# Page numbers loaded into SyncE's registers with no comparison against the cache's size

**Trace summary.** How to read it: one execution, slowest core, us unless ns; L and a number is a source line. 1 busy time by engine, 2 the same in 40 slices (tenths; PEclk the granted TensorE clock), 3 DMA queues, 4 the chain that set the end, 5 groups by cost and what they waited for, 6 DMA issues and landing times. The chain is left out here.

```text
span 1973.3 us, 32744 instructions
## 1 busy us (share of the span) xinstructions
PE 1802.8 (91%) x12023; PEld 1578.6 (80%) x12023; DVE 992.2 (50%) x1934; ACT 634.6 (32%) x1373; POOL 466.3 (24%) x438
## 2 busy tenths in 40 slices
PE   5999999899999678887769879999999999899998
PEld 4878787778888534654558679999999999899998
DVE  4746161688888435344335445444454445443443
ACT  4524221566666322323221111111111110444543
POOL 1412131221111332222001021111111110544543
PEclk8999999899999879999769889999999999899999
DMA  4325224232220178988614121111111110221220
GB/s 158 117 96 162 81 80 144 72 114 90 76 76 12 44 264 279 290 291 290 191 39 164 51 58 53 44 43 43 43 43 43 43 43 29 82 75 58 74 74 23
DMA packets 158312, 199.78 MB, mean 101 GB/s; under 512 B 15921, under 2 KB 104130, under 8 KB 158082
## 3 DMA queue, kind: packets, MB, share of 16 engines
q1 hardware_dynamic: 146578, 178.82, 28.2%
q10 hardware_dynamic: 8736, 10.55, 1.6%
q0 software_dynamic: 2896, 9.05, 1.4%
HBM read 163.25 MB, written 39.27 MB: 103 GB/s over the span
## 5 line engine op out<-in xcount | busy, mean ns | idle before, releaser
L2903 PE MATMUL up_bank<-normed_lo,gate_up_hi 128*128 128x384 f32 (+1 forms) x1056 | 346.4, 328 | 7.2 <-DVE gate_up_lo L2945 7.2
L2905 PE MATMUL up_bank<-normed_hi,gate_up_lo 128*128 128x384 f32 (+1 forms) x1056 | 346.4, 328 | 0.0
L2904 PE MATMUL up_bank<-normed_hi,gate_up_hi 128*128 128x384 f32 (+1 forms) x1056 | 346.3, 328 | 0.0
L2903 PEld LDWEIGHTS up_bank<-normed_lo,gate_up_hi 128*128 128x128 f32 x1056 | 198.9, 188 | 7.4 <-DVE gate_up_lo L2945 7.4
L2904 PEld LDWEIGHTS up_bank<-normed_hi,gate_up_hi 128*128 128x128 f32 x1056 | 198.8, 188 | 0.0
L2905 PEld LDWEIGHTS up_bank<-normed_hi,gate_up_lo 128*128 128x128 f32 x1056 | 198.8, 188 | 0.0
L3114 DVE TENSOR_TENSOR normed_lo<-hidden,normed_hi 128x1088 fp32r<-128x1088 f32 x89 | 116.5, 1316 | 151.6 <-ACT normed_hi L3048 151.6
L3095 PE MATMUL down_bank<-normed_lo,normed_hi 128*128 128x384 f32 x528 | 174.3, 330 | 8.8 <-POOL normed_lo L3080 8.6
L2939 POOL TENSOR_TENSOR gate_up_lo<-gate_up_raw,gate_up_hi 128x2048 fp32r<-128x2048 f32 x20 | 92.1, 4606 | 380.5 <-ACT gate_up_hi L2912 380.5
L3080 POOL TENSOR_TENSOR normed_lo<-down_raw,normed_hi 128x256 fp32r<-128x256 f32 x88 | 136.1, 1550 | 184.2 <-ACT normed_hi L3056 184.2
L2917 ACT ACTIVATE silu<-up_bank 128x384 f32<-128x384 f32 (+1 forms) x66 | 31.2, 473 | 451.0 <-PE up_bank L2905 451.0
(11 more groups left out here) (356 smaller groups left out, 3353.9 us busy)
## 6 DMA issues: line engine op xcount, KB each, us to landing
pages<-in_cache_nsa_kv SPq DMA_DIRECT2D x256, 256.0 KB, 4.1
gate_up_raw<-in_w_gate SPq DMA_DIRECT2D x22, 512.0 KB, 4.0
gate_up_raw<-in_w_up SPq DMA_DIRECT2D x22, 512.0 KB, 5.2
down_raw<-in_w_down SPq DMA_DIRECT2D x8, 1408.0 KB, 6.0
w_in_raw<-in_w_in SPq DMA_DIRECT2D x20, 512.0 KB, 6.0
gla_in<-gla_in_rows SPq DMA_DIRECT2D x8, 896.0 KB, 4.6
gla_in_rows<-y SPq DMA_DIRECT2D x24, 256.0 KB, 2.0
x_in<-in_x_prompt SPq DMA_DIRECT2D x8, 512.0 KB, 4.5
```

What stands on the lines that cost most here:

```text
L2903: nc.tensor.matmul(out, w_hi, x_lo, start=(k == 0), stop=False)
L2904: nc.tensor.matmul(out, w_hi, x_hi, start=False, stop=False)
L2905: last = nc.tensor.matmul(out, w_lo, x_hi, start=False, stop=(k == KT - 1))
```

**Starting point.**

| what | us |
|---|---|
| median of the runs | 1972.56 |
| the profiled execution, its own time | 1975.01 |
| span in its profile | 1973.3 |
| TensorE (PE) busy | 1802.8 (91%) |
| VectorE busy | 992.2 (50%) |
| ScalarE busy | 634.6 (32%) |
| GpSimd busy | 466.3 (24%) |
| mean granted TensorE clock | 0.955 of full speed |
| page transfers of the loop, first issue to last | 692.6 to 943.9 |

**Reference program.**

```python
# cache_nsa_kv (1, 320, 128, 4, 2, 64) f32; page_table (8, 32) int32
past = cache_nsa_kv[l][page_table].reshape(DB, past_len, 4, NSA_KV_HEADS, HEAD_DIM)
ys, r_s, nw_s, st_s = trunk_layer(ys, pos_s, past, state_nsa_win[l], state_gla[l], *w)
# in trunk_layer: compressed keys and values are weighted sums over 32 rows of past[..., 0:2],
# selected blocks come from past[..., 2:4]
```

**Change tried.** The load of the page numbers is given an argument with which the instructions that compare each number with the largest page number of the cache at run time are not emitted. The function is called for four groups in the stage before the samples' and, in a loop on SP, for the other 60.

```diff
         _, numbers = nc.values_load_multi_w_load_instructions(
             self.page_numbers[0:1, bass.ds(n, PAGE_GROUP)], engines=(mybir.EngineType.SP,), min_val=0,
-            max_val=a["cache_nsa_kv"].shape[1] - 1)
+            max_val=a["cache_nsa_kv"].shape[1] - 1,
+            skip_runtime_bounds_check_because="a page table holds numbers of pages of its cache")
```

**Forecast.** Arriving pages, issued by SyncE, were taken to pace the samples' stage, until DMA and TensorE bind. Saving 0.3 us in each of 48 groups gives 14 us: 1972.6 - 14, about 1959 us, range 1943 to 1972.

**Outcome.** New time over old: 0.9912, so faster.

The kernel after takes 1956.18 us in the median of four runs (1955.48 to 1958.56); the kernel before took 1971.9 us on the same chip. The ratio is 0.9912, with a 95% interval of 0.989 to 0.9934: 0.9% faster. The profiled execution took 1958.56 us, and the span of its profile is 1956.8 us, 16.5 less than before.

What follows compares the result with a forecast made beforehand.

Steps and rivals of the forecast that it cites:

- arriving pages paced the stage: Samples' stage: GpSimd waits 147.7 us for pages and TensorE 36.1 us, so page arrival sets the pace.
- SyncE's saving: SyncE's page loop: removing four comparisons saves 0.66 us a group, 40 us over 60 groups, the most credited.
- The cap: Last three pairs: only 0.3 of 0.66 us a group counts before DMA and TensorE bind; 14 us over 48 groups.
- The DMA side: Samples' stage: DMA engines busy 0.88 to 0.89; at full use a group would take 3.4 us instead of 3.8.
- No gain in the first pair of samples: First pair of the samples' stage: it waits more for other work, so it is credited nothing.
- The way to a slower kernel: Samples' stage: fuller DMA queues and contending window loads delay TensorE some 10 us, 1983 us; slower by over 0.5%: 0.04.

**Why the prediction was right, and which of its terms were off.**

**The cause.** The comparisons sat in the serial instruction stream of SyncE, which issues the transfers of cache pages, and it issued them too slowly for their consumers. Without them SyncE had 61.7 us less to do over 60 groups of pages. By the two profiles the loop that issues them became 18.7 us shorter and the kernel 16.5 us. The other 43.0 us became waits of SyncE for free places in the ring of four page groups: from there on the consumers of the pages set the pace. Three runs show it. With the comparisons kept, a transfer that was longer to issue (469 ns instead of 333) at half the bytes made the kernel 1.3% slower. With half of the comparisons left in, the kernel took 1955.64 us, as fast as without any (1956.18). With none of them and only half of the pages fetched it took 1955.25 us. TensorE's clock doesn't explain the gain: with a mean granted clock of 0.961 five executions of the kernel before took 1967.9 to 1972.4 us, and one of the kernel after 1955.5.

**That arriving pages paced the stage was right.** The prediction took this from the waits of GpSimd and TensorE for pages. With 7 of 8 matmuls of the compressed sums left out in 48 groups and the comparisons in place, which took 11.4 us of work from TensorE, the ratio to the kernel before was 0.9984, and TensorE waited longer for pages, 45.2 us instead of 36.1.

**SyncE's saving was mis-sized.** The prediction added durations, 147 + 18 ns for a comparison and 0.66 us for a group, 40 us in all, and called that the most it credited. The trace gives 1.03 us a group and 61.7 us. The forecast didn't suffer, since it let only 0.3 us of a group's saving through. The difference lies between the instructions, as L963 of the kernel before shows in one group, first from 803 to 804 us and then from 804.0 to 804.6 us:

```profile
L963 SPq SEQ_ASSERT  x1: 18/18/18, 803.8 to 803.8; - x1
```

```profile
L963 SPq FUSED_REGOPS  x3: 147/147/157, 803.9 to 804.4; - x3
L963 SPq SEQ_ASSERT  x3: 18/18/18, 804.0 to 804.6; - x3
```

The four asserts of the group start at 803.78, 804.05, 804.30 and 804.55 us: steps of 0.25 to 0.27 us, where the durations of the two instructions add up to 0.165. The cost of a sequencer instruction is read from the distance between starts. The Trainium skill, page "Perfetto Trace Analysis", section Sequencer-only Instruction (DRAIN, etc), says that the profiler reports only the execution of such an instruction, while its wait and the semaphore's propagation stay out of the record. The trace agrees that the records leave time out, 0.1 us for each comparison here; no run shows what fills it.

**The cap was right in size, in part by luck, and only half right in its reason.** The samples are worked on in four pairs of 16 page groups. The prediction let 0.3 us of a group's saving through, 14 us in the last three pairs, because TensorE (3.5 us a group of 3.8) and the DMA engines (0.89 busy) would then bind. From the first group of the second pair to the last group, 47 groups, TensorE took 15.2 us less, 0.32 us a group. The windows of this stretch, before and then after (window, length, busy of TensorE, its weight loads, VectorE, ScalarE, GpSimd, then clock, DMA share, GB/s):

```profile
761.60:951.10 189.50, 159.64 (x1682) 102.06 (x1683) 76.28 (x150) 56.96 (x104) 46.13 (x56) 0.94 0.88 284
```

```profile
760.30:934.60 174.30, 155.47 (x1682) 100.39 (x1681) 78.03 (x151) 55.94 (x104) 41.21 (x56) 0.95 0.87 303
```

A group took 4.03 us before and 3.71 after. Both lie 0.2 us above the prediction's 3.8 and 3.5, which came from the two windows where most was done; that these errors cancel is luck. TensorE's own work, 3.31 us a group after the change, isn't what stopped the saving either. TensorE's waits for pages in the stretch fell from 27.1 to 5.8 us, but its waits for ScalarE and VectorE rose from 3.4 to 13.0. The longest of them (total, times, longest), before and then after:

```profile
PE sample_bank L2013 <- DMA pages<-in_cache_nsa_kv: 27.1, 18, 3.1
PE sample_bank L2039 <- ACT page_k_T L2274: 2.5, 1, 2.5
```

```profile
PE sample_bank L2040 <- ACT page_k_T L2275: 7.9, 3, 2.6
PE sample_bank L2014 <- DMA pages<-in_cache_nsa_kv: 5.8, 3, 4.6
PE sample_bank L2014 <- DVE slc_scores L2434: 2.9, 3, 1.2
```

The consumers' side as a whole held: with half of the pages fetched and no comparisons the kernel was no faster, so delivery was no longer what mattered. The DMA side did not hold as a ceiling. From 800 to 850 us the share went from 0.89 to 0.93 while the rate went from 290 to 320 GB/s: 4% more busy share moved 10% more bytes, so dividing by the share gave too low a ceiling. The Trainium skill, page "DMA: Bandwidth & Descriptors", section Specifications, puts the HBM limit of a core at about 358 GB/s. No run here tests it: 320 GB/s after the change, and 328 with fewer matmuls, lie under it.

**No gain in the first pair of samples was right but for 1.3 us.** TensorE begins the second pair at 760.3 us instead of 761.6. The window from 700 to 750 us, before and then after (columns as above), shows TensorE no busier than before, though pages arrive faster:

```profile
700.00:750.00 50.00, 40.23 (x301) 21.53 (x299) 17.22 (x35) 10.76 (x33) 17.60 (x21) 0.88 0.75 256
```

```profile
700.00:750.00 50.00, 40.36 (x289) 21.32 (x291) 16.95 (x34) 10.67 (x32) 18.22 (x22) 0.88 0.78 274
```

**The way to a slower kernel did not happen.** The prediction's rival had SyncE wait longer in full DMA queues and the pages, crowded with other loads, delay TensorE. The transfers' median time from issue to landing went from 4.1 to 4.5 us, which may be some crowding, but pages were issued early enough that TensorE's waits for them fell from 36.1 to 14.6 us.

**What stays open.** Which part of the consumers' sequence binds now isn't separated. With 7 of 8 of those matmuls left out in 48 groups and no comparisons the kernel took 1951.1 us, about 5 us less than with them. The cut took 11.6 us of work from TensorE, but from the first group of the second pair to the last group only 1.6 us were won in the profile, and TensorE's waits for pages grew there from 5.8 to 10.4 us. A run that cuts TensorE's work and the transfers together was not tried.

**What to carry to other kernels.**

A queue that issues transfers is an engine with its own serial time, although its busy share isn't listed: divide its loop by the groups, take off its waits, and compare with what the consumers need. Work that is taken from such a loop pays only until its own waits begin; here half of the saving was worth as much as all of it. Look for that point by the slack of the next engine, and price sequencer instructions by the distance of their starts.

**What the runs showed of the hardware that was not expected.**

A transfer of half the rows is dearer to issue: 469 ns in the median for 64 rows of 2 KB, against 333 ns for 128 rows of 2 KB. In a loop that SyncE paced this cost more than the halved bytes brought. The register load of two page numbers took 477 ns in the median, that of four 298 ns:

```profile
L963 SPq TENSOR_LOAD <-page_numbers x64: 298/477/532, 439.0 to 919.7; - x64
```

Both loads are faster than the floor of about 600 ns for a tensor_load that the Trainium skill gives (page "DMA: Bandwidth & Descriptors", section Latency and other measured facts); the measurement decides. Why the shorter transfer and the shorter load take longer was not tried.
